# Keys' side of every level of the gated recurrence on GpSimd, queries' side and merges on VectorE

**Trace summary.** How to read it: one execution, slowest core, us unless ns; L and a number is a source line. 1 busy time by engine, 2 the same in 40 slices (tenths; PEclk the granted TensorE clock), 3 DMA queues, 4 the chain that set the end, 5 groups by cost and what they waited for, 6 DMA issues and landing times. The chain is left out here.

```text
span 3981.8 us, 40388 instructions
## 1 busy us (share of the span) xinstructions
PE 3481.9 (87%) x16055; PEld 2713.5 (68%) x16055; DVE 1792.2 (45%) x2748; ACT 1161.9 (29%) x1835; POOL 974.5 (24%) x414
## 2 busy tenths in 40 slices
PE   4999978998999799999897777799998835799998
PEld 3887735865888588888786653278887713467886
DVE  5994566654331323456207856522202088442211
ACT  2232323324442321121421133233223214443222
POOL 0001301432444122323220001034442300013443
PEclk8999988999999899999997778699998957699999
DMA  4222402451323123334210010022331200012332
GB/s 169 95 96 90 150 30 99 163 174 50 99 93 97 54 85 101 132 136 146 68 59 6 1 43 6 16 77 99 95 95 60 76 0 14 0 43 80 96 97 83
DMA packets 91047, 315.87 MB, mean 79 GB/s; under 512 B 10726, under 2 KB 12518, under 8 KB 89962
## 3 DMA queue, kind: packets, MB, share of 16 engines
q1 hardware_dynamic: 88492, 304.90, 23.4%
q10 hardware_dynamic: 2368, 8.39, 0.6%
HBM read 311.16 MB, written 2.10 MB: 79 GB/s over the span
## 5 line engine op out<-in xcount | busy, mean ns | idle before, releaser
L239 POOL TENSOR_TENSOR terms<-streams,terms 128x1024 fp32r<-128x1024 f32 (+2 forms) x410 | 974.3, 2377 | 2981.4 <-ACT terms L227 2981.4
L444 PE MATMUL bank<-terms,terms 128*128 128x512 f32 (+2 forms) x4096 | 1521.1, 371 | 127.3 <-DVE terms L650 58.5
L445 PE MATMUL bank<-terms,terms 128*128 128x512 f32 (+2 forms) x4096 | 1513.7, 370 | 0.0
L446 PE MATMUL bank<-terms,terms 128*128 128x512 f32 (+2 forms) x4096 | 1511.7, 369 | 0.0
L227 ACT ACTIVATE terms<-streams 128x1024 fp32r<-128x1024 f32 (+1 forms) x462 | 475.6, 1030 | 1818.6 <-PE bank L446 1658.6
L444 PEld LDWEIGHTS bank<-terms,terms 128*128 128x128 f32 x4096 | 780.1, 190 | 285.4 <-issue 133.4
L446 PEld LDWEIGHTS bank<-terms,terms 128*128 128x128 f32 x4096 | 780.5, 191 | 128.8
L445 PEld LDWEIGHTS bank<-terms,terms 128*128 128x128 f32 x4096 | 781.6, 191 | 122.8
L1403 DVE TENSOR_TENSOR stage<-stage,bank 128x256 f32<-128x256 f32 (+1 forms) x88 | 54.6, 622 | 598.6 <-ACT stage L1393 598.6
L910 DVE SCALAR_TENSOR_TENSOR arena<-arena,vec 128x512 f32<-128x512 f32 x240 | 162.5, 745 | 0.2
L598 PE MATMUL bank<-sq,mean 128*128 128x512 f32 (+2 forms) x226 | 108.0, 626 | 54.1 <-ACT sq L615 54.1
(11 more groups left out here) (290 smaller groups left out, 3190.7 us busy)
## 6 DMA issues: line engine op xcount, KB each, us to landing
streams<-in_ffn_w SPq DMA_DIRECT2D x104, 512.0 KB, 3.3
streams<-in_w_mod SPq DMA_DIRECT2D x72, 512.0 KB, 3.4
streams<-in_w_up SPq DMA_DIRECT2D x44, 512.0 KB, 3.2
streams<-in_w_gu SPq DMA_DIRECT2D x44, 512.0 KB, 3.5
streams<-in_w_ada SPq DMA_DIRECT2D x32, 512.0 KB, 3.3
streams<-in_w_down SPq DMA_DIRECT2D x32, 512.0 KB, 3.5
streams<-in_w_v SPq DMA_DIRECT2D x24, 512.0 KB, 3.9
streams<-in_ffn_w SPq DMA_DIRECT2D x24, 384.0 KB, 3.2
```

The source lines that it names most:

```text
L239: gp.tensor_tensor(self.low(m), self.raw(n), self.high(m), ALU.subtract).then_inc(self.low_made.sem, 1)
L444: pe.matmul(out, high[:, at], x_high, start=kk == start, stop=False)
L445: pe.matmul(out, high[:, at], x_low, start=False, stop=False)
L446: mm = pe.matmul(out, low[:, at], x_high, start=False, stop=kk == kts - 1)
```

**Timings so far.**

| | before |
|---|---|
| median of 3 runs, us | 3986.44 (3984.21 to 3989.53) |
| the profiled execution's own time, us | 3983.62 |
| its span, us | 3981.8 |
| TensorE matmul busy, us | 3481.9 (87%) |
| VectorE busy, us | 1792.2 (45%) |
| ScalarE busy, us | 1161.9 (29%) |
| GpSimd busy, us | 974.5 (24%) |
| mean granted TensorE clock, share of full | 0.918 |
| the stage's levels run, us of the span | 2113 to 2297 |
| VectorE busy in 2130 to 2305, us | 153.1 of 175 |
| TensorE busy in 2130 to 2305, us | 127.2 of 175 |
| GpSimd busy in 2130 to 2305, us | 0 |
| granted TensorE clock in there | 0.67 to 0.77 |

**Task.**

```python
def hgrn2_chunk_scan(q, k, v, log_f):
    """Chunkwise S_t = diag(f_t) S_{t-1} + k_t v_t^T, o_t = S_t^T q_t, scanned in token order."""
    ...
    def step(state, inp):
        qb, kb, vb, fb = inp
        b = jnp.cumsum(fb, axis=2)
        diff = b[:, :, :, None, :] - b[:, :, None, :, :]
        decay = jnp.exp(jnp.where(scan_order[:, :, None], diff, -jnp.inf))
        scores = jnp.einsum('bhtd,bhtsd,bhsd->bhts', qb, decay, kb)
        o = jnp.einsum('bhts,bhse->bhte', scores, vb) + jnp.einsum('bhtd,bhde->bhte', qb * jnp.exp(b), state)
        b_last = b[:, :, -1:, :]
        state = jnp.exp(b_last[:, :, 0, :, None]) * state + jnp.einsum('bhsd,bhse->bhde', kb * jnp.exp(b_last - b), vb)
        return state, o
```

**Change tried.** GpSimd gets a program of its own in the stage: the two products of the keys' side at every level (keys times `suf` into `both`, and the extension of `suf`). VectorE keeps the queries' two products and the merges. New semaphores order them: `keyed` and `suffixed` come from GpSimd, `halved` and `multiplied` from VectorE.

```diff
-                    pe.wait_ge(*ready(9 * n + lev + 1))
+                    if lev:
+                        pe.wait_ge(*keyed(levels * n + lev))
+                        pe.wait_ge(*halved(levels * n + lev))
+                    else:
+                        pe.wait_ge(*ready(2 * n + 1))
...
+        @block.gpsimd
+        def _(gp):
+
+            for n, (h, d) in enumerate(units):
+                for lev in range(1, levels + 1):
+                    m = 1 << (lev - 1)
+                    qh, kh, edge = 1 - d, d, m - 1 if d == 0 else 0
+                    p4, s4, k4, x = (x.rearrange("p (b s m) -> p b s m", s=2, m=m)
+                                     for x in (pres[n % 2], suf, keys[n % 2], both[lev % 2]))
+                    if lev == 1:
+                        gp.wait_ge(*ready(2 * n + 1))
+                    if lev > 2:
+                        gp.wait_ge(*scored(8 * n + lev - 1))
+                    elif n:
+                        gp.wait_ge(*scored(8 * n))
+                    if lev > 1:
+                        gp.wait_ge(*suffixed(levels * n + lev - 1))
+                    gp.tensor_tensor(x[:, :, kh, :], k4[:, CTX // (2 * m):, kh, :], s4[:, CTX // (2 * m):, kh, :], ALU.mult
+                                     ).then_inc(keyed.sem, 1)
+                    if lev > 1:
+                        gp.wait_ge(*multiplied(levels * n + lev - 1))
+                    gp.wait_ge(*keyed(levels * n + lev))
+                    gp.tensor_tensor(s4[:, :, kh, :], s4[:, :, kh, :],
+                                     p4[:, :, qh, edge:edge + 1].to_broadcast([P, TOK // (2 * m), m]), ALU.mult
+                                     ).then_inc(suffixed.sem, 1)
...
-                    dve.tensor_tensor(x[:, :, kh, :], k4[:, nctx:, kh, :], s4[:, nctx:, kh, :], ALU.mult
-                                      ).then_inc(d_.sem, 1)
                     dve.tensor_tensor(x[:, :, qh, :], q4[:, :, qh, :], p4[:, nctx:, qh, :], ALU.mult
-                                      ).then_inc(ready.sem, 1)
-                    dve.wait_ge(*d_(at + 1))
-                    dve.tensor_tensor(s4[:, :, kh, :], s4[:, :, kh, :],
-                                      p4[:, :, qh, edge:edge + 1].to_broadcast([P, nb, m]), ALU.mult
-                                      ).then_inc(d_.sem, 1)
+                                      ).then_inc(halved.sem, 1)
                     if 1 < lev < levels:
+                        dve.wait_ge(*halved(levels * n + lev))
                         merge(n, lev - 1)
-                    dve.wait_ge(*ready(9 * n + lev + 1))
-                    dve.wait_ge(*d_(at + 2))
+                    dve.wait_ge(*halved(levels * n + lev))
+                    dve.wait_ge(*suffixed(levels * n + lev))
                     dve.tensor_tensor(p4[:, :, qh, :], p4[:, :, qh, :],
                                       p4[:, :, kh, edge:edge + 1].to_broadcast([P, nb, m]), ALU.mult
-                                      ).then_inc(d_.sem, 1)
-                    dve.wait_ge(*d_(at + 3))
+                                      ).then_inc(multiplied.sem, 1)
+                    dve.wait_ge(*multiplied(levels * n + lev))
```

More of the change, by code:

```diff
@@ L145, in __init__ @@
         self.parted = sig("parted")
+        self.halved = sig("halved")
+        self.multiplied = sig("multiplied")
         self.stored = sig("stored")
@@ L1584, in stage_hgrn @@
     state = spare[:, TOK:2 * TOK].rearrange("p (c d) -> p c d", d=P)
-    gated, ready, scored, merged, turned, turn_copied, kv_done, states, summed, taken, placed = k.more[0:11]
+    gated, ready, scored, merged, turned, turn_copied, kv_done, states, summed, taken, placed, keyed, suffixed = k.more
+    halved, multiplied = k.halved, k.multiplied
     B = k.bank
@@ L1668, in _ @@
                         sums(n - 1)
-                pe.wait_ge(*ready(9 * n + 9))
+                pe.wait_ge(*ready(2 * n + 2))
                 if n:
@@ L1739, in _ @@
                     nb = TOK // (2 * m)
-                    at = len(links)
-                    links.extend([1, 1, 1])
-                    dve.tensor_tensor(x[:, :, kh, :], k4[:, nctx:, kh, :], s4[:, nctx:, kh, :], ALU.mult
-                                      ).then_inc(d_.sem, 1)
                     dve.tensor_tensor(x[:, :, qh, :], q4[:, :, qh, :], p4[:, nctx:, qh, :], ALU.mult
-                                      ).then_inc(ready.sem, 1)
-                    dve.wait_ge(*d_(at + 1))
-                    dve.tensor_tensor(s4[:, :, kh, :], s4[:, :, kh, :],
-                                      p4[:, :, qh, edge:edge + 1].to_broadcast([P, nb, m]), ALU.mult
-                                      ).then_inc(d_.sem, 1)
+                                      ).then_inc(halved.sem, 1)
                     if 1 < lev < levels:
+                        dve.wait_ge(*halved(levels * n + lev))
                         merge(n, lev - 1)
-                    dve.wait_ge(*ready(9 * n + lev + 1))
-                    dve.wait_ge(*d_(at + 2))
+                    dve.wait_ge(*halved(levels * n + lev))
+                    dve.wait_ge(*suffixed(levels * n + lev))
                     dve.tensor_tensor(p4[:, :, qh, :], p4[:, :, qh, :],
                                       p4[:, :, kh, edge:edge + 1].to_broadcast([P, nb, m]), ALU.mult
-                                      ).then_inc(d_.sem, 1)
-                    dve.wait_ge(*d_(at + 3))
+                                      ).then_inc(multiplied.sem, 1)
+                    dve.wait_ge(*multiplied(levels * n + lev))
                     if lev == 1:
@@ L1771, in stage_hgrn @@
     n = len(units)
-    for s, m in ((gated, n), (ready, 9 * n), (scored, 8 * n), (merged, 6 * n), (placed, 2 * n), (turned, n), (turn_copied, n),
-                 (kv_done, n), (states, n), (summed, n), (taken, n), (k.dve_done, len(links))):
+    for s, m in ((gated, n), (ready, 2 * n), (halved, levels * n), (multiplied, levels * n), (scored, 8 * n), (merged, 6 * n), (placed, 2 * n), (turned, n), (turn_copied, n),
+                 (kv_done, n), (states, n), (summed, n), (taken, n), (keyed, levels * n), (suffixed, levels * n),
+                 (k.dve_done, len(links))):
         s.counted(m)
```

**Effect.** The kernel needs nearly the same time, 0.19% less.

| | before | changed |
|---|---|---|
| median, us | 3985.86 (20 runs) | 3979.40 (20 runs) |
| ratio to before | | 0.9981, 95% interval 0.9974 to 0.9988 |
| profiled execution: own time / span, us | 3983.62 / 3981.8 | 3979.74 / 3977.9 |
| VectorE busy, us | 1792.2 | 1776.0 |
| GpSimd busy, us | 974.5 | 1086.9 |

The account below looks back on a forecast made before the run. VectorE was taken to bound the stage at 2.34 us a level; 2.94 us after the change costs 34 us over 56 levels, less 14 us of overlap: 20 us slower, 4006 us, range 3974 to 4048.

Parts of the forecast that it names:

- Exclusion between the engines: In each level, VectorE's products with both inputs in SBUF wait while GpSimd holds shared SBUF access; four products run one after another.
- The sizes of GpSimd's products: Per level, scaled by columns from 1573 ns for 640: 0.63 us for 256 columns, 0.94 for 384, 1.57 together.
- The sum of the ring: Per level, 0.43 + 0.54 + 0.63 + 0.94 = 2.54 us, plus four handovers of 0.1: 2.94 against 2.34, 34 us over 56.
- 2.34 us for all 56 levels: In the stage of the kernel before, each of 56 levels was taken at 2.34 us, with VectorE never idle.
- 14 us back from what overlaps at the head of a unit: GpSimd works under state carry, level-0 merge and output copies: some 1.8 us in each of eight units, 14 us back.
- bound the whole stage: VectorE bounds the stage of the kernel before: 2.34 us a level without idling, TensorE waiting 0.27 us for it.
- TensorE's 2.07 us as the floor of the other side: If the engines overlap, a level falls to TensorE's 2.07 us at its reduced clock: 56 times 0.27 us, 15 us saved.
- The rival forecast: Stage levels: low-part median has another cause, engines overlap, 15 us saved, 3971 us; faster by over 0.2% was given 0.18.

Follow-up runs that it names:

- the keys alone: Only the scaled keys (128x256) made on GpSimd, the suffix product back on VectorE, against the changed kernel: 3980.08 us, ratio to before 0.9980.

**Why the prediction was wrong.**

The main cause of the measured gain: the merge (0.73 us on VectorE), which used to stand in line with VectorE's four products, now runs beside GpSimd's suffix product in the late levels. VectorE's and GpSimd's products with both inputs in SBUF don't run side by side. With the merges of levels 1 to 5 cut to a few columns, the kernel before gained 17.9 us and the changed one 7.0 us, and the move to GpSimd then made the kernel slower (3972.4 against 3968.0 us). From the second to the seventh prefix product of a unit (there are eight units, 0 to 7, and the figures are means over 1 to 6) the changed kernel is 0.69 us shorter with full merges, and 0.82 us longer with cut ones. Against this gain stand GpSimd's slower products and the parts of a unit without a merge. The kernel gained 6.5 us in the median, and the stage 3.6 us in the profiled executions.

**Exclusion between the engines: right.** From VectorE's products for the low parts, which take 679 ns at their shortest and 1835 in the median, the prediction read that VectorE's products with two inputs in SBUF and GpSimd's products keep each other out. In the changed kernel the 128x256 product of VectorE had a median of 0.82 us, against 0.42; with one operand of each of VectorE's two products taken from PSUM and nothing else moved it was back at 0.42, the level fell from 2.23 to 1.80 us and the kernel to 3966.3 us, while the same operands left the kernel before at 3988.0 us. The Trainium skill, SBUF — State Buffer, section "Who interferes with whom", states it: a VectorE instruction with two SBUF inputs contends with a GpSimd instruction that reads SBUF, and one with at most one SBUF input, outside the 2-port performance modes, of which a tensor_tensor has none, does not. The runs agree in both halves, the second by the product with one PSUM operand, 0.42 us beside GpSimd as without it. The merge, which has its data in PSUM, had a median of 0.735 us in the changed kernel and 0.724 in the kernel before.

**The sizes of GpSimd's products: near.** Estimated were 0.63 and 0.94 us; unhindered they took 0.73 and, in late levels, 0.84 us, the same sum of 1.57 us.

**The sum of the ring: wrong, and this is the step that failed.** The prediction took a level for the sum of four products that exclude each other, 2.54 us, and added 0.1 us for each of four handovers from one product to the next: 2.94 us. A late level took 2.23 us. These are the rows of one in the changed kernel (L1779 the prefix, L1772 the queries', L1706 the keys' and L1711 the suffix product):

```profile
2173.36 0.56 DVE L1779 TENSOR_TENSOR streams<-streams 128x384 f32<-128x384 f32 x1
2173.40 1.10 POOL L1706 TENSOR_TENSOR streams<-arena 128x256 f32<-128x256 f32 x1
2173.95 0.82 DVE L1772 TENSOR_TENSOR streams<-arena,streams 128x256 f32<-128x256 f32 x1
2174.64 0.85 POOL L1711 TENSOR_TENSOR arena<-arena,streams 128x384 f32<-128x384 f32 x1
2175.59 0.56 DVE L1779 TENSOR_TENSOR streams<-streams 128x384 f32<-128x384 f32 x1
```

The level is 0.04 us to the start of the keys' product, its 1.10, 0.14 to the suffix product, its 0.85, and 0.10 to the next prefix product. The 1.10 us are 0.73 of the product's own and 0.37 of waiting for the prefix product, which had been counted at 0.54. The queries' product, counted at 0.43, adds nothing: the suffix product starts 0.14 us after the keys' product is reported done, and takes 0.85 us, just as it does (0.15 and 0.85) where VectorE's operands come from PSUM. The three steps between products are 0.28 us, not 0.40. The error is 0.71 us a level, which over 56 levels is 40 us, the largest term of the sum; 0.60 of it are the two VectorE products. The timeline of the kernel before already had one product start ahead of the reported end of another: 0.34 us after the one at 2173.30, which was reported at 0.43.

```profile
2173.64 0.42 DVE L1744 TENSOR_TENSOR streams<-arena,streams 128x256 f32<-128x256 f32 x1
```

**2.34 us for all 56 levels: too simple.** A level without a merge took less before, 1.91 us from the sixth to the seventh prefix product. There no merge can hide the slower engine, and this interval grew by 0.32 us. The four intervals from the second to the sixth prefix product, which have a merge each, shrank by 0.26, 0.21, 0.43 and 0.11 us.

**14 us back from what overlaps at the head of a unit: wrong.** The prediction took off 1.8 us a unit, as GpSimd can work under the carry, the first merge and the output copies. With its own level corrected to 2.23 us in place of 2.34, seven levels give back 0.77 us a unit, and the whole unit became 0.86 us shorter (23.81 to 22.95), so hardly 0.1 us is left for the 1.8. GpSimd did work under the carry, but from the last prefix product of a unit to the first of the next the time grew by 0.91 us, as nothing hides GpSimd's products of level 1, of which the suffix product alone took 1.23 us. Part of that was hidden: VectorE waits for TensorE's products for the carry before it can start the carry. Its idle time there was 11.9 us in the kernel before and 8.2 us in the changed one (sum and count); without the carry behind the last unit (4.4 and 5.6 us) it was 7.5 and 2.6 us:

```profile
  PE bank L1678: 11.9, 8
```

```profile
  PE bank L1685: 8.2, 5
```

In four of seven units of either kernel the carry started 7.81 us after the last prefix product of the unit before, so there the 0.91 us cost nothing. Over the units 1 to 6 the way from that prefix product to the carry grew by 0.26 us in the mean, from 7.24 to 7.50, and the way from the carry to the second prefix product shrank by 0.41: together 0.15 us a unit. So VectorE did not bound the whole stage, as the prediction had it.

**TensorE's 2.07 us as the floor of the other side: wrong.** The rival forecast had levels falling to what TensorE took in the row shown. With one operand of VectorE's two products in PSUM intervals fell to 1.66 us, and eight matmuls of a level took 1.13 us in many levels of the changed kernel. The granted clock differs in the same 25 us; first the kernel before, then the changed one (columns: window, length, busy us of PE, PEld, DVE, ACT and POOL with counts, granted clock, DMA share, GB/s):

```profile
2155.00:2180.00 25.00, 19.18 (x104) 17.20 (x102) 21.73 (x46) 3.36 (x7) 0.00 (x0) 0.67 0.00 1
```

```profile
2155.00:2180.00 25.00, 16.21 (x100) 14.59 (x98) 20.76 (x34) 3.74 (x8) 14.17 (x14) 0.80 0.00 1
```

The clock moves between its levels of 1.2 and 2.4 GHz in both; eight matmuls that took 2.07 us in the row of the kernel before, at a granted clock of 0.50, took 1.13 us in the changed kernel where it was 1.00, so the 2.07 us were no bound. The levels' intervals of the kernel before don't depend on it: VectorE has hardly a gap in them, and all but the first and the one with the output copy are the same to 0.02 us in all units.

**What stays open.** The stage accounts for 3.6 us and the medians differ by 6.5; the two profiled executions themselves differ by 3.9 us (3983.62 and 3979.74). In the stage the units 1 to 6 gained 5.1 us and the last 1.4, and what lies ahead of the second unit and behind the last level lost 3.0. Outside the stage the profiled execution of the changed kernel was 2.3 us longer ahead of it and 2.6 us shorter behind it; among eight profiled kernels with the same code there, the part ahead ran from 2107.9 to 2114.2 us and the part behind from 1670.8 to 1676.3, so neither difference can be put down to the change. The granted clock from 2130 to 2305 us was 0.73 before and 0.76 in the changed kernel; how much of VectorE's shorter wait for TensorE at the carry comes from that was not settled. Nor was it settled whether the suffix product on GpSimd costs anything beyond the keys alone (the stage says 3.6 us, the medians nothing).

**What to carry to other kernels.**

Products that moved from VectorE to GpSimd didn't run beside VectorE's products with two inputs in SBUF; they ran beside what VectorE does with PSUM. Before such a move, look for the VectorE work with at most one SBUF input that fits under GpSimd's part, and for the stretches that have none, as they will lengthen: here by 0.32 and 0.91 us a unit. And follow the chain row by row, from start to start, rather than adding up all reported durations: here 2.54 us of durations and 0.4 us of handovers were 2.23 us of chain, as one product of 0.42 us lay beside the chain and the wait for another was 0.37 us and not its 0.54. Where a stage also waits for a third engine, as for TensorE at the carry, look there too: a stretch that grows ahead of such a wait can cost less than it grew.

**What the runs showed of the hardware that was not expected.**

- A waiting instruction is reported from the time it was ready to start. GpSimd's 128x256 product, reported at 1.10 us from 2173.40, stood behind VectorE's product of 2173.36 to 2173.92. Only 0.58 us are left from there to its reported end at 2174.50, and it takes 0.73 us unhindered, so it went on some 0.15 us ahead of the reported end on VectorE. The Trainium skill, SBUF — State Buffer, section "A bandwidth-pool intuition that's wrong (but worth ruling out)", measured a DMA whose descriptors GpSimd writes as blocked until about 115 ns after VectorE's end; for these products the trace differs.
- GpSimd's suffix product depends on the length of the blocks it walks over, at the same 384 columns. With one operand of VectorE's products in PSUM it took 1.00 us at blocks of 4 columns, 0.91 at 8, 0.87 at 16, 0.85 at 32 and 0.84 at 64. VectorE's suffix product in the kernel before took 0.55 us in every level, and GpSimd's keys' product 0.73 us from level 3 on.
- Two products that start within 0.01 us at the head of a unit go GpSimd first: VectorE's 128x256 product of level 1 is reported at 1.11 us there in all eight units, in the changed kernel and in the one with PSUM operands from level 2 on, and GpSimd's at 0.84. In the changed kernel:

```profile
2182.16 0.84 POOL L1706 TENSOR_TENSOR arena<-arena 128x256 f32<-128x256 f32 x1 [4.44 <-DVEq L1757]
2182.17 1.11 DVE L1772 TENSOR_TENSOR arena<-arena,streams 128x256 f32<-128x256 f32 x1
```
